# Hybrid decoder step: other column chunks, squares summed on TensorE and a fused factor in the last down projection

## The edit

The chunks become 420, 420 and 252 columns wide instead of 392, 392 and 308. In the last chunk the squares of blocks 12 to 15 are not added by GpSimd: TensorE adds them in the same PSUM group as the two accumulators, one matmul with the matrix of ones for each. ScalarE multiplies by the gain only the six blocks that GpSimd finishes; for the ten others VectorE multiplies by gain and factor in one operation (`STT`, scalar_tensor_tensor) in place of a plain product.

```diff
-CLAST = [(0, 392), (392, 784), (784, 1092)]
+CLAST = [(0, 420), (420, 840), (840, 1092)]
+YP = (2, 5, 8, 10, 13, 15)
@@ def pe_total(t):
-        pe.wait_ge(*at('accl', t, 14))
-        pe.wait_ge(*at('accl', t, 15))
+        e = 12 if t == 2 else KC
+        pe.wait_ge(*at('accl', t, e - 2))
         mm(pc[:, 0:b - a], onesf[:, :], accf[:, a:b], True, False)
-        mm(pc[:, 0:b - a], onesf[:, :], acce[:, a:b], False, True).then_inc(*up('pe_fin', ('rsl', t)))
+        pe.wait_ge(*at('accl', t, e - 1))
+        i_ = mm(pc[:, 0:b - a], onesf[:, :], acce[:, a:b], False, t < 2)
+        for dm in range(e, KC):
+            pe.wait_ge(*at('sql', t, dm))
+            i_ = mm(pc[:, 0:b - a], onesf[:, :], sq2[dm % 4][:, 0:b - a], False, dm == KC - 1)
+        i_.then_inc(*up('pe_fin', ('rsl', t)))
@@ def act_last():
-                act.wait_ge(*at('sql', t, dm))
-                act.activation(out=RH[:, dm, a:b], in_=RH[:, dm, a:b], func=AF.Copy, scale=gains[:, GI['fin'], dm:dm + 1]).then_inc(*up('act_fin', ('yw', t, dm)))
+                if dm in YP:
+                    act.wait_ge(*at('sql', t, dm))
+                    act.activation(out=RH[:, dm, a:b], in_=RH[:, dm, a:b], func=AF.Copy, scale=gains[:, GI['fin'], dm:dm + 1]).then_inc(
+                        *up('act_fin', ('yw', t, dm)))
@@ def dve_y(t, d4):
             if dm not in YP:
-                dve.wait_ge(*at('yw', t, dm))
-                TT(RH[:, dm, a:b], RH[:, dm, a:b], rstdf[:, a:b], MUL).then_inc(*up('dve_fin', ('y', t, dm)))
+                STT(RH[:, dm, a:b], RH[:, dm, a:b], gains[:, GI['fin'], dm:dm + 1], rstdf[:, a:b], MUL, MUL).then_inc(*up('dve_fin', ('y', t, dm)))
@@ def pool_last():
-                if dm >= 2:
+                if 2 <= dm < (12 if t == 2 else KC):
```

More of the change, by code:

```diff
@@ L1846, in dve_ffn @@
         dve_down(len(FG) - 2)
-    YP = (2, 5, 8, 10, 13, 15)
     def dve_y(t, d4):
```

## The computation

```python
def conv_ffn(hn, prev, w_g, w_u, c_w, c_b, w_d):
    gc, new_prev = causal_conv(hn @ w_g, prev, c_w)
    return (jax.nn.silu(gc + c_b) * (hn @ w_u)) @ w_d, new_prev
...
    f, ffn_new = conv_ffn(rmsnorm(h, nf), ffn_prev, w_fg, w_fu, fc_w, fc_b, w_fd)
    return h + f, conv_new, s_new, ffn_new
...
    y_prompt = rmsnorm(hp, norm_final)      # x * rsqrt(mean(x*x) + EPS) * g
    y_sample = rmsnorm(hs, norm_final)
```

## Baseline

| | us |
|---|---|
| median of 3 runs (lowest to highest) | 2177.68 (2175.56 to 2236.01) |
| the profiled execution | 2176.75 |
| its span on the slowest core | 2175.7 |

### One profiled run, no edit

The page is one execution under the profiler, slowest core; times in us unless marked ns, Lnnn a source line. Parts: engine busy times, 40 slices in busy tenths (PEclk is TensorE's granted clock), DMA queues, the critical chain, the costliest instruction groups (busy, mean ns, idle before and its releaser), DMA issues.

```text
span 2175.7 us, 34605 instructions; the slowest of 8 cores (2163.4 to 2175.7 us)
## 1 busy us (share of the span) xinstructions
PE 2008.4 (92%) x13828; PEld 1292.8 (59%) x13828; DVE 943.3 (43%) x1424; ACT 494.3 (23%) x807; POOL 336.4 (15%) x319
## 2 busy tenths in 40 slices
PE   4797998899999999899978999999999999999994
PEld 2565877555665665555544666666666666666653
DVE  4644311345663332344745544434434433434346
ACT  4434211221331321211154111101101201211054
POOL 1120000001111000000013112102102101122047
PEclk9898999999999999999999999999999999999997
DMA  9523775785436647998953443344344344344324
GB/s 256 143 69 59 146 140 98 165 208 147 79 55 147 164 92 134 160 157 155 169 103 70 78 78 70 67 78 72 65 78 74 64 78 74 62 78 76 77 40 162
DMA packets 47661, 233.29 MB, mean 107 GB/s; under 512 B 5088, under 2 KB 11792, under 8 KB 28688
## 3 DMA queue, kind: packets, MB, share of 16 engines
q0 software_dynamic: 26448, 170.37, 44.8%
q1 hardware_dynamic: 21056, 60.71, 8.2%
HBM read 378.47 MB, written 22.96 MB: 185 GB/s over the span
## 4 chain that ended last, share of the span: by engine, by line
PE 78%; DMA 9%; DVE 4%; issue 4%; ACT 3%; POOL 2%; DVEq 0%; SPq 0%; ACTq 0%; POOLq 0%
PE pa L426 43%; PE pb L426 30%; PE pd L426 2%; PE pc L426 2%; DMA s_ws<-w_xv 2%; DMA s_ws<-cache_mem_v 2%; DMA s_stg<-x_all 2%; DMA s_s0b<-state_gla 1%; DVE s_RH L1400 1%; POOL s_accg L1928 1%; DMA o_mv<-s_ostg 1%; DMA s_ws<-w_xq 1%; DMA s_ws<-w_xk 1%; DVE s_xTp L1403 0%; DVE s_acc L1400 0%
## 5 line engine op out<-in xcount | busy, mean ns | idle before, releaser
L426 PE MATMUL pa<-s_RA,s_ws 128*128 128x364 bf16 x4400 | 714.5, 320 | 19.6 <-DMA s_ws<-w_k 4.7
L426 PEld LDWEIGHTS pa<-s_RA,s_ws 128*128 128x128 bf16 x4400 | 426.3, 98 | 277.5 <-issue 31.2
L426 PE MATMUL pb<-s_RA,s_ws 128*128 128x364 bf16 x2352 | 380.2, 317 | 5.2 <-DVE s_gs L1403 2.3
L426 PE MATMUL pa<-s_RB,s_ws 128*128 128x364 bf16 (+2 forms) x2016 | 326.3, 317 | 7.0 <-DVE s_RH L1400 4.8
L426 PEld LDWEIGHTS pb<-s_RA,s_ws 128*128 128x128 bf16 x2352 | 227.8, 97 | 142.0 <-issue 8.0
L426 PEld LDWEIGHTS pa<-s_RB,s_ws 128*128 128x128 bf16 x2016 | 194.9, 97 | 126.1 <-issue 11.5
L426 PE MATMUL pb<-s_RB,s_ws 128*128 128x364 bf16 (+2 forms) x1536 | 253.5, 319 | 9.0 <-DVE s_RH L1400 5.6
L1400 DVE TENSOR_TENSOR s_RH<-pa,s_RH 128x364 f32<-128x364 f32 (+3 forms) x224 | 161.5, 726 | 131.7 <-PE pa L426 121.8
L426 PEld LDWEIGHTS pb<-s_RB,s_ws 128*128 128x128 bf16 x1536 | 149.5, 98 | 100.5 <-issue 13.0
L1400 DVE TENSOR_TENSOR s_gs<-pb,s_rstdf 128x1092 f32<-128x1092 f32 x43 | 55.7, 1296 | 261.3 <-PE pb L426 261.3
L1406 DVE SCALAR_TENSOR_TENSOR s_cc<-s_gs,s_cf,s_cc 128x1027 f32<-128x1027 f32 (+3 forms) x176 | 125.2, 772 | 68.5 <-ACT s_cc L1366 68.2
(11 more groups left out here) (413 smaller groups left out, 1751.9 us busy)
## 6 DMA issues: line engine op xcount, KB each, us to landing
s_ws<-w_fgu POOLq DMA_DIRECT2D x44, 1024.0 KB, 8.1
s_ws<-w_fd POOLq DMA_DIRECT2D x22, 1024.0 KB, 7.9
s_ws<-cache_mem_k POOLq DMA_DIRECT2D x14, 1024.0 KB, 10.5
s_ws<-w_conv POOLq DMA_DIRECT2D x24, 512.0 KB, 6.2
s_ws<-cache_mem_v POOLq DMA_DIRECT2D x12, 1024.0 KB, 12.1
s_RH<-x_all SPq DMA_DIRECT2D x16, 546.0 KB, 24.6
s_ws<-w_xk POOLq DMA_DIRECT2D x8, 1024.0 KB, 10.3
s_ws<-w_xv POOLq DMA_DIRECT2D x8, 1024.0 KB, 9.3
```

The source lines that it names most:

```text
L426: return pe.matmul(out, lhsT=lhsT, rhs=rhs, start=first, stop=last, skip_group_check=True)
```

## Measured

The edit hardly moved the run time (-0.28%).

| | before | after |
|---|---|---|
| median of 22 runs (us) | 2178.39 | 2173.41 |
| lowest run (us) | 2173.20 | 2167.63 |
| profiled execution, slowest core's span (us) | 2175.7 | 2167.7 |

The ratio of the times is 0.9972, 95% interval 0.9963 to 0.9981: 6.1 us faster (4.1 to 8.1), 0.28%. The comparison, here and in the experiments, leaves disturbed executions out, so the ratio is not that of the two medians. The forecast was 2172.5 us.

What follows compares the result with a forecast made beforehand. In the last 94 us no single engine is always busy: TensorE paces chunk 0, VectorE and GpSimd alternate in chunks 1 and 2, the end is serial. Terms +1.5 +1.0 +1.4 -2.0 -0.5 -5.4 -0.8 = -4.8 from about 2177: 2172.5 us, range 2168.0 to 2178.0.

Steps and rivals of the forecast that it cites:

- Chunk 0, wider by 7%: Chunk 0, paced by TensorE at 1.33 us per block of 8 matmuls: 28 more columns cost +1.5 us.
- From the last residual add to the last products: Kernel's end: the total no longer waits for GpSimd's queue; square, matmul, factor and hand-overs take 2.6 us against 8.0: -5.4 us.
- The last products, narrower: Last products of chunk 2: they shrink from 7.81 us to 6.4 plus 0.6 for the two-multiplication form: -0.8 us.
- The way to the first products of chunk 1: Chunk 0 +1.5 us; chunk 1 GpSimd +1.6 less perhaps 0.6 from ScalarE's dropped products; early chunk 2 about -2.
- the -2.0: Early part of chunk 2: smaller sums save about 2 us.
- Chunk 2 on VectorE: Ten products of chunk 1 grow 0.8 us, plus 0.6 for two multiplications; residual adds of 252 columns save some 0.5.
- The rival of the forecast: Two-multiplication form suffers more beside GpSimd: 0.4 us on each of twenty products, 8 us, giving 2180.5 us; no chance stated.

Runs made afterwards that it cites:

- the other five kernels: Chunk widths alone; squares on TensorE alone; two-multiplication products alone; whole change without TensorE squares; before with chunk 1's factor earlier: ends 94.94, 91.38, 92.74, 93.27, 94.94 us.
- fused factor: Kernel before with only VectorE's two-multiplication products and without ScalarE's ten products: end 92.74 us against 95.00, time ratio 0.9990 (0.9980 to 1.0000).

## Looking back

### Why the prediction was nearly right

The forecast was 2172.5 us, 4.8 us less, and 6.1 us less (4.1 to 8.1) was measured; the end of the kernel by the trace is 4.5 us shorter (95.0 to 90.5 us from the first matmul of the last projection, mean of 8 cores). The main cause was named rightly: with four squares of the last chunk summed on TensorE, the last total no longer waits for GpSimd's sums and products, and the last products start 3.12 us behind the last residual add in place of 8.02. That edit alone shortened the end by 3.6 us, and taking it out of the whole change gave 2.8 us back. The rest of the sum came out near in part by luck: two reasons in it were wrong, and two misses cancel.

Term by term (a product here is the multiplication of a finished block by the norm factor; times are means of the 8 cores where no core is named):

- Chunk 0, wider by 7%: forecast +1.5 us. Measured 1.42 us per block in place of 1.33, over 16 blocks +1.5 us. Right.
- From the last residual add to the last products: forecast -5.4 us (8.0 to 2.6), because TensorE's total waits for squares only. Measured -4.9 (8.02 to 3.12 us). Right but for half a microsecond. The time is 2.75 us on four cores and 3.49 on the other four: the last two sums take 1.28 us where TensorE's clock is back at full speed and 2.02 us where it is at half.
- The last products, narrower: forecast -0.8 us. Measured 7.81 to 6.75 us, -1.06. The operation with two multiplications was charged 0.06 us each; in the mean it costs 0.03 us each (1,110 to 1,140 ns at 392 columns): 0.06 where GpSimd is idle, nothing beside it.
- The way to the first products of chunk 1: forecast +0.5 us, from +1.5 for chunk 0, +1.0 for chunk 1 (+1.6 for GpSimd's wider sums, -0.6 because ScalarE drops ten products) and -2.0 because the sums at the start of chunk 2 are smaller. Measured +0.70, and the pieces fit: GpSimd's last sum of chunk 0 ends 1.6 us later, its sums of chunk 1 take 1.3 us longer, and from there to the first product it is 3.17 us in place of 5.39, -2.2. But the reason given for the -2.0 was wrong, and that the size fits is luck. The new chunk widths alone took only 0.3 us off that piece (5.39 to 5.10), and put these products 3.24 us later. The ten dropped ScalarE products alone, taken at 0.6 us, gave 2.6 us: the 0.6 in chunk 1, and 2.0 in this piece (5.39 to 3.38). Before, ScalarE reached the Ln for chunk 1's factor 2.3 us after TensorE had delivered its total, because the squares and products of seven blocks of chunk 2 stood ahead of it. In the trace before this could be seen: the Ln at 2140.07 followed straight on ScalarE's own product, not on TensorE.
- Chunk 2 on VectorE, from the first product of chunk 1 to the last residual add: forecast +0.9 us, +1.4 for ten wider products with two multiplications and -0.5 for narrower residual adds. Measured 13.19 to 12.96 us, -0.2. The products were mis-sized: on core 6 the ten take 11.0 us in sum in place of 10.8. The forecast scaled a mean of 1.11 us; in the trace a product of 392 columns takes 0.56 us while GpSimd is idle and 1.2 to 1.4 beside it, so it depends on what GpSimd does meanwhile. Beside GpSimd's sums for chunk 2, now 252 columns in place of 308, slowed products took 1.10 to 1.13 us in place of 1.19 to 1.21; only beside GpSimd's own products of the wider chunk did they get longer (1.46 to 1.48 in place of 1.37 to 1.40). That this is the whole reason was read from the traces and not tried.
- Left out of the sum: the stores. From VectorE's last product to the end it took 5.95 us before and 6.93 after, +1.0 us. Compute ends 5.5 us earlier, the kernel 4.5. This is the least certain piece: it was 5.5 to 6.5 us in the other five kernels, and within one kernel it differs by 1.7 to 4.1 us over the cores.

The misses in chunk 2 (-1.1 us against the forecast) and in the stores (+1.0) cancel. These differences, +0.70 -0.23 -4.91 -1.06 +0.98, make the 4.5 us.

The rival of the forecast, that the operation with two multiplications would suffer more beside GpSimd, did not come true: beside GpSimd it took 1.2 to 1.4 us at 392 columns, as the plain product did, and with this operation alone (and ScalarE's ten products gone) the end was 2.3 us shorter. The parts do not quite add: chunk widths alone -0.1 us, squares on TensorE -3.6, fused factor -2.3, together -5.9 against -4.5 for all. Up to the last product they do (+0.4, -4.2 and -2.0 against -5.5). Most of the rest is in the stores, whose windows show it. Core 6 before and then after; the columns are stretch, length, busy PE, PEld, DVE, ACT and POOL, granted TensorE clock, DMA share, GB/s:

```profile
2160.00:2165.00 5.00, 1.32 (x3) 0.34 (x1) 2.43 (x3) 0.89 (x2) 2.40 (x3) 0.50 0.17 38
2165.00:2170.00 5.00, 0.00 (x0) 0.00 (x0) 5.00 (x8) 0.00 (x0) 3.87 (x4) 0.50 0.53 186
2170.00:2175.70 5.70, 0.00 (x0) 0.00 (x0) 0.38 (x1) 0.00 (x0) 0.00 (x0) 0.50 0.85 280
```
```profile
2152.00:2157.00 5.00, 1.11 (x4) 0.39 (x3) 2.81 (x4) 1.60 (x4) 3.46 (x5) 0.71 1.05 281
2157.00:2161.00 4.00, 0.00 (x0) 0.00 (x0) 3.95 (x7) 0.00 (x0) 2.50 (x3) 0.50 1.03 203
2161.00:2167.70 6.70, 0.00 (x0) 0.00 (x0) 0.00 (x0) 0.00 (x0) 0.00 (x0) 0.50 0.81 202
```

Before, the DMA share had fallen to 0.17 in the 5 us in which the last factor came, so that little was under way when the last stores began. After, the stores of chunk 1 are still under way when those of chunk 2 come, and the share is 1.03 to 1.05 until the last product. That this crowding is the lost microsecond was read from the traces and not tried by a run of its own.

### What to carry to other kernels

Where an engine works through a fixed order, look for what stands ahead of the operation that a whole stage waits for: here taking four sums out of GpSimd's queue was worth 3.6 us, and taking products from in front of ScalarE's Ln 2.3. Moving columns between chunks only shifts work (no gain by itself). Price an edit at each hand-over of the chain, not by the engine's busy time. Before scaling a mean by the number of columns, look whether it mixes operations that ran alone with operations that were held up. And look at the stores once compute no longer sets the end by itself.

### What the runs showed of the hardware

The same sums in PSUM took different times on cores of one run. Core 0 and then core 6 after, in stretches that begin at the same point of the work (columns as above):

```profile
2138.00:2142.50 4.50, 3.52 (x8) 2.15 (x8) 4.50 (x6) 1.44 (x4) 4.46 (x5) 0.65 0.52 191
2142.50:2145.50 3.00, 2.02 (x4) 1.14 (x4) 0.42 (x2) 1.42 (x4) 1.72 (x2) 0.50 0.89 315
```
```profile
2146.50:2151.00 4.50, 3.77 (x8) 2.15 (x8) 4.50 (x6) 1.47 (x4) 4.46 (x5) 0.62 0.66 191
2151.00:2154.00 3.00, 1.28 (x4) 0.59 (x4) 0.44 (x2) 2.04 (x5) 1.75 (x2) 1.00 0.91 296
```

On both the clock fell (0.65 and 0.62) behind 2.4 us with almost no matmul (0.02 and 0.04 us of it, at a granted clock of 1.00); on core 6 it was back at full speed, 2.4 GHz, for the last two sums, on core 0 it stayed at half, 1.2 GHz (granted 0.50). That is 0.74 us of the 3.49 between last residual add and last product.

The time of a VectorE product with both inputs in SBUF depends on GpSimd. From the timeline of core 6 before (start, length): a product while GpSimd is almost idle, one beside GpSimd's work, a residual add, and GpSimd's sum held up by a product and then undisturbed by one.

```profile
2120.73 0.55 DVE L1400 TENSOR_TENSOR s_RH<-s_RH,s_rstdf 128x392 f32<-128x392 f32 x1
...
2125.26 1.38 DVE L1400 TENSOR_TENSOR s_RH<-s_RH,s_rstdf 128x392 f32<-128x392 f32 x1
2126.17 1.34 POOL L1976 TENSOR_TENSOR s_acce<-s_acce,s_sq 128x392 f32<-128x392 f32 x1
2126.55 0.55 DVE L1400 TENSOR_TENSOR s_RH<-pa,s_RH 128x392 f32<-128x392 f32 x1
...
2131.04 1.02 POOL L1976 TENSOR_TENSOR s_acce<-s_acce,s_sq 128x392 f32<-128x392 f32 x1
```

So the mean of 1.11 us is made of 0.55 to 0.57 us and of 1.2 to 1.4. A residual add, with one input in PSUM, takes 0.55 to 0.57 us whether GpSimd works or not. The form with a gain beside the two inputs takes 0.61 to 0.63 us alone and 1.2 to 1.4 beside GpSimd, no more than the plain one there. The Trainium skill, "SBUF — State Buffer", section "SBUF: two separate sides", says that a VectorE operation with two SBUF inputs and a GpSimd operation that reads SBUF take one shared port pair in turn. The trace agrees that each slows the other (0.55 to 1.38 us, and 1.02 to 1.34); whether the loser stands still for all of the other's time, as the page says, no run here shows.
